# Four of the first router's six modulation pieces summed by VectorE during the convolution's out-projection

**Profile.** The page is one execution under the profiler, slowest core; times in us unless marked ns, Lnnn a source line. Parts: engine busy times, 40 slices in busy tenths (PEclk is TensorE's granted clock), DMA queues, the critical chain, the costliest instruction groups (busy, mean ns, idle before and its releaser), DMA issues.

```text
span 1993.6 us, 56691 instructions
## 1 busy us (share of the span) xinstructions
PE 1775.0 (89%) x23868; PEld 1227.3 (62%) x23869; DVE 1016.0 (51%) x2422; ACT 418.9 (21%) x838; POOL 559.6 (28%) x423
## 2 busy tenths in 40 slices
PE   7999989999999997999989966666669989999998
PEld 4544456656666664645766744444447767788887
DVE  3798156666676677247255633333347985110001
ACT  2001242211111214115342211111113224110001
POOL 0000026766766772001034523222257000100000
PEclk9999989999999998999989988888889899999999
DMA  9854177999999999514289999999996264433320
GB/s 364 323 207 169 42 264 324 429 428 429 410 430 411 430 428 392 194 46 158 85 330 417 430 429 428 429 428 428 429 409 218 102 234 171 169 127 127 129 104 21
DMA packets 109379, 574.31 MB, mean 288 GB/s; under 512 B 4977, under 2 KB 10225, under 8 KB 84593
## 3 DMA queue, kind: packets, MB, share of 16 engines
q1 hardware_dynamic: 108720, 570.72, 71.3%
q10 hardware_dynamic: 576, 2.43, 0.3%
HBM read 572.08 MB, written 1.05 MB: 287 GB/s over the span
## 4 chain that ended last, share of the span: by engine, by line
PE 64%; DMA 25%; DVE 7%; issue 2%; ACT 2%; SPq 1%; DVEq 0%; ACTq 0%
PE bank L355 25%; DMA ring<-in_expert_w_up 16%; PE bank L569 14%; DMA ring<-in_expert_w_down 8%; PE bank L541 4%; PE bank L999 4%; PE bank L519 3%; PE bank L616 3%; DVE b L1059 2%; PE bank L426 1%; ACT b L1879 1%; PE bank L915 1%; DVE b L1685 1%; DVE h_t L1059 1%; PE bank L718 1%
## 5 line engine op out<-in xcount | busy, mean ns | idle before, releaser
L569 PE MATMUL bank<-ring,b 128*32 128x128 f32 (+1 forms) x13600 | 517.8, 309 | 129.2 <-DMA ring<-in_expert_w_gate 67.1
L569 PEld LDWEIGHTS bank<-ring,b 128*32 128x32 f32 x13600 | 398.9, 115 | 302.5 <-issue 152.6
L1059 DVE TENSOR_TENSOR h_t<-h_t,bank 128x512 f32<-128x512 f32 (+1 forms) x696 | 349.5, 563 | 307.8 <-PE bank L541 307.8
L355 PE MATMUL bank<-h_t,ring 128*128 128x256 f32 (+1 forms) x1600 | 427.0, 429 | 5.9 <-ACT h_t L1879 5.9
L1879 ACT ACTIVATE b<-bank 128x256 f32<-128x256 f32 (+4 forms) x371 | 142.1, 400 | 1267.4 <-PE bank L569 742.3
L355 PEld LDWEIGHTS bank<-h_t,ring 128*128 128x128 f32 x1600 | 308.9, 194 | 117.6 <-issue 78.7
L2308 POOL TENSOR_SCALAR b<-b 128x1024 f32<-128x1024 f32 (+1 forms) x85 | 195.1, 2295 | 58.3 <-POOL b L2316 33.6
L2316 POOL TENSOR_TENSOR b<-b 128x512 f32<-128x512 f32 (+1 forms) x85 | 88.8, 1045 | 404.7 <-PE bank L541 404.7
L541 PE MATMUL bank<-b 32*128 32x512 f32 (+1 forms) x1392 | 171.0, 562 | 8.2 <-DVE h_t L1059 4.7
L1059 DVE TENSOR_TENSOR b<-b,bank 128x128 f32<-128x128 f32 (+3 forms) x124 | 49.9, 406 | 233.4 <-PE bank L355 155.1
L2311 POOL TENSOR_TENSOR b<-b,b 128x1024 f32<-128x1024 f32 (+1 forms) x85 | 161.4, 1899 | 7.1
(11 more groups left out here) (306 smaller groups left out, 1438.0 us busy)
## 6 DMA issues: line engine op xcount, KB each, us to landing
ring<-in_expert_w_gate SPq DMA_DIRECT2D x64, 2048.0 KB, 18.4
ring<-in_expert_w_up SPq DMA_DIRECT2D x64, 2048.0 KB, 20.7
ring<-in_expert_w_down SPq DMA_DIRECT2D x64, 2048.0 KB, 20.9
ring<-in_ada_w SPq DMA_DIRECT2D x24, 2048.0 KB, 14.1
ring<-in_w_mod SPq DMA_DIRECT2D x12, 2048.0 KB, 11.3
ring<-in_w_in SPq DMA_DIRECT2D x6, 2048.0 KB, 10.8
ring<-in_w_ffn_gate SPq DMA_DIRECT2D x5, 2048.0 KB, 8.5
ring<-in_w_ffn_up SPq DMA_DIRECT2D x5, 2048.0 KB, 7.7
```

Of the source, the lines that this page charges most:

```text
L355: last = pe.matmul(o, lhs(k), rhs(k), start=(k == 0), stop=(k == nk - 1))
L569: last = pe.matmul(b[32 * m:32 * m + 32, 0:width], lhs[:, k, :], rhs[:, k, m * width:(m + 1) * width], start=(k == 0), stop=(k == nk - 1), ...
L1059: return dv.tensor_tensor(o, a, b, op)
```

**Old kernel.**

- median of 3 runs: 1992.66 us
- span of the profiled execution: 1993.6 us
- busy: TensorE, VectorE, ScalarE, GpSimd: 1775.0, 1016.0, 418.9, 559.6 us
- mean granted TensorE clock: 0.953
- out-projection, norm, router: 194 to 300.2 us
- first layer's expert products begin: 300.2 us

**Task.**

```python
def ada_split(cond, w, b):
    return jnp.split(jax.nn.silu(cond) @ w + b, 6, axis=-1)
...
    for i in range(DEPTH):
...
        sh1, sc1, g1, sh2, sc2, g2 = [m[:, None, :] for m in ada_split(c, ada_w[i], ada_b[i])]
        csh1, csc1, cg1, csh2, csc2, cg2 = ada_split(c_ctx, ada_w[i], ada_b[i])
...
        x_lat = layer_norm(DEEPNORM_ALPHA * x_lat + g1 * y_lat, ln1_g[i], ln1_b[i])
        h_lat = x_lat * (1.0 + sc2) + sh2
...
            y = hier_moe(jnp.concatenate([h_lat.reshape(-1, d), h_ctx.reshape(-1, d)], axis=0), *moe_w)
...
def hier_moe(tokens, w1, b1, w2, b2, w_gate, w_up, w_down):
    n = tokens.shape[0]
    p1 = jax.nn.softmax((tokens @ w1 + b1).astype(jnp.float32), axis=-1)
    p_grp, grp = lax.top_k(p1, 1)
...
    gate = p_grp * jax.nn.softmax(top_val, axis=-1)
    expert = grp * EXPERTS_PER_GROUP + top_idx
    return grouped_experts(tokens, expert, gate.astype(tokens.dtype), w_gate, w_up, w_down)
```

**Change tried.** Pieces 12 to 15 are no longer multiplied by TensorE. While TensorE runs the out-projection, VectorE multiplies each feature chunk of a piece's weights by the condition's value of that partition and adds the eight chunks up, once for each of the two condition rows. TensorE then sums over the 128 partitions with 16 products for two pieces at a time (`sum_ahead`), and turns each pair once (`turn_ahead`), ahead of the logits. Pieces 16 and 17 move among the token turns. The slots of pieces 12 to 15 are free when VectorE has summed them.

```diff
 EARLY_SUMMED = (4, 5, 6)
-ROUTER0 = ((12, 13), (14, 15), (16, 17))
+ROUTER0 = ((), (16, 17), ())
+AHEAD = ((12, 13), (14, 15))
 ROUTER1 = ((24,), (25, 26), (27,))
...
         expert_at = sb("expert_at", NE, I32)
+        strip = sb("strip", 40)
         banks = ctx.enter_context(nc.psum_tensor("bank", [P, 8 * 512], F32))
...
         tok_in = v3(b12, 0, 4, D)
+
+        ahead_sum = [[[b12[:, 4096 + 2048 * g + 1024 * i + 512 * src:4608 + 2048 * g + 1024 * i + 512 * src] for src in range(2)]
+                      for i in range(2)] for g in range(2)]
+        ahead_chunks = {piece_chunk(p): 2 * i + 2 for i, p in enumerate(AHEAD[0] + AHEAD[1])}
 
...
                     piece(p)
+                if layer == 0:
+                    for g in range(2):
+                        turn_ahead(g)
                 group("v", logits)
...
                                                    later[0:NE, :], start=True, stop=True))
-                    piece(pieces[2][0])
                     pe.wait_ge(sem("order_ready"), 2)
...
                 mark(f"piece{p}")
+
+            def sum_ahead(g):
+
+                pe.wait_ge(sem("ahead_summed"), 4 * g + 4)
+
+                def emit(b):
+                    for r in range(4):
+                        for j in range(4):
+                            last = pe.matmul(b[32 * j:32 * j + 32, 0:P], strip[:, 7 - r:39 - r],
+                                             ahead_sum[g][r // 2][r % 2][:, j * P:(j + 1) * P],
+                                             start=(r == 0), stop=(r == 3), tile_position=(0, 32 * j))
+                    return last
+                group("a", emit)
+                mark(f"ahead{g}")
+
+            def turn_ahead(g):
+                pe.wait_ge(a_free, marks[f"ahead{g}"][1])
+                group("a", lambda b: transposes(b, [(0, b3[:, P * g:P * g + P])]))
 
...
             mark("y_conv")
+            for g in range(2):
+                sum_ahead(g)
             norm_sums(0, TOK)
...
             step(dv.memset(b3[:, :], 0.0))
+            step(dv.memset(strip[:, :], 0.0))
             dv.wait_ge(sem("params"), 32)
             done()
+            step(dv.memset(strip[:, 7:8], 1.0))
             def take_tokens(ks):
...
             dv.tensor_copy(st[:, 0:1], mods[:, 0:1]).then_inc(sem("mods_ready"), 1)
+
+            def sum_piece(g, i):
+
+                n = piece_chunk(AHEAD[g][i])
+                wt = chunk(n, KD, 512)
+                dv.wait_ge(slot_loaded[n % RING], 16 * (n // RING + 1))
+                for k in range(KD):
+                    for src in range(2):
+                        o, c = ahead_sum[g][i][src], cond_s[:, k, src:src + 1]
+                        if k == 0:
+                            step(dv.tensor_scalar(o, wt[:, 0, :], c, None, ALU.mult))
+                            continue
+                        dv.wait_ge(step.sem, step.n - 1 + (src if k == KD - 1 else 0))
+                        ins = dv.scalar_tensor_tensor(o, wt[:, k, :], c, o, ALU.mult, ALU.add)
+                        if k < KD - 1:
+                            step(ins)
+                        else:
+                            ins.then_inc(sem("ahead_summed"), 1)
+
+            for g in range(2):
+                for i in range(2):
+                    sum_piece(g, i)
             residual(0, H, TOK, a_free, marks["y_conv"][1] - 8)
...
                     take_piece(p)
+                if layer == 0:
+                    for g in range(2):
+                        b = v3(full(), 0, 4, 32)[:, :, 0:4].rearrange("p j (i s) -> p j i s", i=2)
+                        taken(act(MOD[1][:, 8 * g:8 * g + 8, :].rearrange("p (i j) s -> p j i s", i=2), b, ACT.Copy))
                 for i in range(2 * tiles):
...
             gated(0, 2, TOK, H)
+            for g in range(2):
+                b = full()
+                taken(act(b3[:, P * g:P * g + P], b[:, 0:P], ACT.Copy))
             norm_stats(0, TOK)
...
 
+            def slot_read(n):
+
+                if n in ahead_chunks:
+                    sp.wait_ge(sem("ahead_summed"), ahead_chunks[n])
+                    return
+                v, a = read_by[n]
+                sp.wait_ge(v_full, v)
+                if a:
+                    sp.wait_ge(a_full, a)
+
             def straight(name, chunks, first=0):
...
                     if n >= RING:
-                        v, a = read_by[n - RING]
-                        sp.wait_ge(v_full, v)
-                        if a:
-                            sp.wait_ge(a_full, a)
+                        slot_read(n - RING)
                     load(n, src)
...
                 for j in range(6):
-                    v, a = read_by[n0 + j - RING]
-                    sp.wait_ge(v_full, v)
-                    if a:
-                        sp.wait_ge(a_full, a)
+                    slot_read(n0 + j - RING)
                     load(n0 + j, ws[j % 3][j // 3])
```

**Effect.** The edit hardly moved the run time (+0.15%).

The changed kernel took 1995.85 us (median of 14 runs, 1992.87 to 1999.57) against 1992.72 us (14 runs, 1989.02 to 1997.66): ratio 1.0015, 95% interval 1.0008 to 1.0022. It is slower by about 3 us, within the 0.2% that the prediction took for likeliest. A run's time is about 1.9 us more than its span (1999.57 against 1997.7 us). The first profile of the changed kernel is that of its slowest run, so it is read here with a second and a third one. By the same 1.9 us, an estimate, the first profile of the kernel before (span 1993.6 us) is of a run of about 1995.5 us, above that kernel's median; it is read with a second one too.

A forecast was written before the change was run, and what follows sets the result against it. What counts was TensorE's entry into the expert loop, at 300.2 us. Terms: +0.8 - 3.7 + 3.3 = +0.4 us, and +3 us at about an even chance if the clock falls before the logits; forecast 1994.0 us, range 1988.5 to 1998.5.

The forecast's parts named there:

- the branch that came, with slow logits: Before the logits: TensorE idles some 5 us, the clock falls, logits nearly double from 3.90 us, about 3 us more.
- the even chance given: Chance that the clock falls in TensorE's idle time before the logits, adding about 3 us to the path.
- The sums fit behind the out-projection: VectorE's four sums, 64 passes over 128x512, take 42 to 47 us and just fit before the out-projection ends at 252.7 us.
- Their products cost 0.8 us: Two groups of TensorE products for the sums, ahead of the norm sums, add about 0.8 us.
- Removing pieces 12 and 13 saves nothing, and may leave the logits at half clock: Ahead of the logits: these 3.70 us ran while TensorE waited for VectorE's scaling; without them the clock may fall.
- The pieces between the ordering products save 3.7 us: Two pieces of 3.64 us each go; the dispatch then waits for VectorE, about 3.7 us earlier.
- Dispatch, spread and first gate products at half clock return 3 to 3.5 us: After the ordering: without the two pieces that restored full clock, these probably run at half clock, losing 3 to 3.5 us.
- Earlier loads buy nothing: Expert stage: loading the first six chunks earlier gains nothing itself; slots refill only after TensorE's last gate product of the first expert.

**Why the prediction was right.**

The forecast was 1994.0 us within 1988.5 to 1998.5 us, with a difference under 0.2% as the likeliest; 1995.85 us came, 3 us or 0.15% slower, and 0.14% when measured again. The direction leaned as forecast; the balance was right and several of its terms were not. In the branch that came, with slow logits, the terms add up to +3.4 us: +0.8 for the new products, -3.7 for the pieces taken from between the ordering products, +3.3 for a dispatch at half clock, +3 for the logits. The parts measured below add up to +2.8 us. That the two agree is in part luck, since the errors of the terms cancel. Half of the 3 us, for the even chance given, would have made the sum 1994.6 and not 1994.0 us.

**The main cause of the loss.** The change adds more to the path ahead of the experts than it takes off. From the end of the out-projection to the first refill of a weight slot, the mean of two profiles before is 58.8 us and of three after 61.6 us. The 2.8 us between them are close to the measured loss of 3 us. By parts (means): the way to the logits, with the products of the sums ahead of the norm, +1.8 us, the logits +1.95 us, the choice of experts +0.7 us, the ordering -2.6 us, dispatch and first expert +0.9 us. The two largest losses stood in every profile of the changed kernel. The +0.7 us come from one profile alone, that of the slowest run (16.59 us, against 13.2 us in the two others and 13.6 us before). Without it the stretch is 60.0 us, 1.2 us over the mean of before, whose own two profiles have 60.36 and 57.32 us. And a run's time varies outside the stretch too: two runs of the changed kernel with 59.90 and 60.11 us there took 1993.09 and 1997.16 us. So the parts are shown; that they add up to the measured loss is not shown beyond these five profiles. The times of the experiments alone do not separate the parts: their intervals against the kernel before are about 2 us wide to either side and overlap.

**The sums fit behind the out-projection: right.** Estimated at 42 to 47 us of VectorE, they took 40.3 us and ended 7.5 us before the out-projection did.

**Their products cost 0.8 us: too low.** They are 32 products, but each shows as two rows of the trace, and the 64 rows take 1.96 us in series. (A piece's 8 times 4 products are 32 as well and show as 64; the description of the kernel before calls them 64 products.) The way to the logits was 18.41 us with four pieces summed, 17.54 us with two (and GpSimd's clearings moved to ScalarE) and 16.86 us with none, all three with norm sums that ended at half clock: the products cost 1.55 us.

**Removing pieces 12 and 13 saves nothing, and may leave the logits at half clock: right, but the fall came earlier, and the chance was set too low.** The forecast let the clock fall, with an even chance, in the wait that the pieces left. It fell before, in the norm sums, in all ten profiles, those of the kernel before among them, and in nine it was still at 0.50 when they ended. What the pieces did was to bring it back. With 4.5 us of waiting in their place, the logits took 6.53, 5.43 and 5.56 us instead of 3.90 us, and 5.35 us with the clearings moved to ScalarE. With products in that place, the pieces themselves or dummy products of the same size, they took 3.67 to 3.90 us in all six profiles. With the dummy products the kernel took 1992.76 us. In both profiles of before the pieces had cost no time. The earlier weight loads are not the reason: the DMA engines were as full during the logits with the dummy products as without (share 1.03 and 1.01). The Trainium skill (TensorE: Matmul & The Clock Gate, "What's actually happening") has half speed as the default there, and recent activity lifts it. These ten profiles agree.

**The pieces between the ordering products save 3.7 us: mis-sized, and it was no fixed number.** The part takes 6.25 us after the change (mean of three profiles), 3.8 us less than in the first profile of before and 1.4 us less than in the second, where the same two pieces took 3.40 and 1.96 us instead of 3.64 us each. So part of the expected gain was time at half clock that the kernel before does not have in every run. The Trainium skill (TensorE: Matmul & The Clock Gate, "What's actually happening") says that one kernel can come out differently here from run to run; these two profiles agree.

**Dispatch, spread and first gate products at half clock return 3 to 3.5 us: too high.** Only the dispatch did: it took 3.64, 3.13 and 3.18 us instead of 1.93 us, 1.2 to 1.7 us more. The full clock was back for most of what follows: the spread took 1.30, 1.14 and 1.14 us (1.14 us before), the first gate products 1.96 us (1.95 us before). From the start of the dispatch to the first refill the mean grew by 0.9 us; the two profiles of before themselves have 16.43 and 15.27 us there, with waits of 0.59 and 0.95 us in the first.

**Earlier loads buy nothing: right.** Expert weights were issued 15 us earlier (250.95 against 265.86 us). TensorE still began the experts when the router let it, and the refills follow TensorE. The slots that VectorE freed from 213 us on were not loaded before 250.95 us, since SyncE loads in program order and waited with an earlier load until the out-projection ended at 250.38 us.

**What the forecast did not see.** VectorE's operation on 33 columns took 3.98 us in one profile of three, while GpSimd cleared the sums, and about 0.3 us in the two others; in both profiles of before it took 0.79 us. In the slowest run the choice of experts is 3.4 us longer with it than in the two others. Moving the clearings to ScalarE gave 1992.93 us. In a kernel with only two pieces summed, the runs lay between 1992.8 and 2001.9 us, and between 1991.0 and 1996.4 us with the same move, on another chip. That it is a part of the loss is shown for the one profile; how often it strikes in the timed runs, and whether the change makes it more frequent, stays open. Dummy products and moved clearings together gave 1992.4 us, no better than either: there the dummies ran at half clock for longer and delayed the logits by 1.4 us against the kernel with dummy products alone.

**What to carry to other kernels.**

Before work is taken off TensorE, look at the granted clock ahead of it and behind it: products in a wait cost nothing here as long as they ended before the wait did, and they brought back the full clock for the next ones on the path, so price the next stage at half clock as well. Where they ran at half clock for longer (6.15 us instead of 3.70), they delayed that stage by 1.1 us. A gain that rests on the clock in one profile should be read from two or three profiles of the kernel before. And count the instructions of new products from the rows of like ones in the trace, where one product here shows as two.

**What the runs showed of the hardware.**

VectorE can lose to GpSimd for much longer than one instruction. GpSimd cleared the expert sums with eight operations of 0.52 to 0.57 us each, and one more. VectorE's 33-column operation, 0.18 us for the next one of its shape where no clearing ran, ended each time within about 0.1 us of the end of a clearing. In both profiles of before it started 0.23 us after GpSimd's first clearing and ended with the second, after 0.79 us. In two profiles of the changed kernel it started 0.26 us after and ended with the first, after 0.30 and 0.31 us. In the slowest run it started 0.26 us after, too, and ended with the ninth, after 3.98 us. Why it was passed over there is not known. The Trainium skill (SBUF — State Buffer, "SBUF: two separate sides") has the two engines share a pair of ports: a GpSimd instruction, or a VectorE instruction in one of the page's two-port modes, holds it to its end, and the other engine blocks. That each wait ended with a clearing agrees with that; whether this operation ran in such a mode no row shows, and that the port was the cause was not measured by itself. The 3.98 us do not follow from one instruction's hold.
